# The last attention layer's value products turned round: V stationary in two output halves, normalised probabilities

**Trace summary.** The page is one execution under the profiler, slowest core; times in us unless marked ns, Lnnn a source line. Parts: engine busy times, 40 slices in busy tenths (PEclk is TensorE's granted clock), DMA queues, the critical chain, the costliest instruction groups (busy, mean ns, idle before and its releaser), DMA issues.

```text
span 967.2 us, 21905 instructions
## 1 busy us (share of the span) xinstructions
PE 953.2 (99%) x8166; PEld 924.2 (96%) x8166; DVE 680.5 (70%) x1294; ACT 546.3 (56%) x1043; POOL 180.1 (19%) x215
## 2 busy tenths in 40 slices
PE   9999999999999999999999999999999999999997
PEld 8899989999999999899999999999989999999885
DVE  6799979777765557688676675567687867677543
ACT  6576775566654436667544554447684754454442
POOL 8000001643424443000111121120200011111000
PEclk9999999999999999999999999999999999999999
DMA  9835326465565557335767668683162566763651
GB/s 279 208 109 175 131 88 194 156 203 190 178 215 186 201 178 191 116 88 149 201 180 198 173 178 217 193 212 117 45 212 73 142 186 183 198 185 119 207 181 59
DMA packets 206192, 161.81 MB, mean 167 GB/s; under 512 B 8703, under 2 KB 193636, under 8 KB 206118
## 3 DMA queue, kind: packets, MB, share of 16 engines
q1 hardware_dynamic: 202816, 153.83, 52.5%
q0 software_dynamic: 2880, 6.59, 3.5%
q10 hardware_dynamic: 422, 0.37, 0.1%
HBM read 158.67 MB, written 2.10 MB: 166 GB/s over the span
## 4 chain that ended last, share of the span: by engine, by line
PE 88%; DVE 8%; ACT 2%; issue 1%; DMA 1%; ACTq 0%; DVEq 0%
PE bank L676 25%; PE bank L678 25%; PE bank L677 25%; DVE w_lo L2112 3%; PE bank L1011 3%; PE bank L999 2%; PE bank L981 2%; PE bank L790 1%; ACT w_hi L1471 1%; DVE work L2328 1%; DVE work L2531 1%; DMA work<-final_norm_g_in 1%; PE bank L967 1%; PE bank L896 1%; ACT work L1669 1%
## 5 line engine op out<-in xcount | busy, mean ns | idle before, releaser
L2112 DVE TENSOR_TENSOR w_lo<-raw,w_hi 128x1024 fp32r<-128x1024 f32 (+2 forms) x302 | 358.6, 1192 | 169.2 <-ACT w_hi L1471 166.7
L676 PE MATMUL bank<-hh,w_hi 128*128 128x256 f32 x1360 | 383.8, 282 | 0.7 <-ACT work L1632 0.3
L677 PE MATMUL bank<-hl,w_hi 128*128 128x256 f32 x1360 | 380.3, 280 | 0.0
L678 PE MATMUL bank<-hh,w_lo 128*128 128x256 f32 x1360 | 380.3, 280 | 0.0
L1471 ACT ACTIVATE w_hi<-raw 128x1024 fp32r<-128x1024 f32 (+2 forms) x302 | 302.6, 1020 | 116.7 <-PE bank L678 115.7
L676 PEld LDWEIGHTS bank<-hh,w_hi 128*128 128x128 f32 x1360 | 255.9, 188 | 2.1 <-issue 1.1
L677 PEld LDWEIGHTS bank<-hl,w_hi 128*128 128x128 f32 x1360 | 255.9, 188 | 0.2
L678 PEld LDWEIGHTS bank<-hh,w_lo 128*128 128x128 f32 x1360 | 255.9, 188 | 0.0
L3081 POOL TENSOR_TENSOR hidl<-work,hidh 128x256 f32 (+1 forms) x76 | 82.4, 1084 | 339.8 <-ACT hidh L1782 339.8
L676 PE MATMUL bank<-hidh,w_hi 128*128 128x256 f32 x496 | 138.8, 280 | 0.2
L677 PE MATMUL bank<-hidl,w_hi 128*128 128x256 f32 x496 | 138.4, 279 | 0.0
(11 more groups left out here) (371 smaller groups left out, 1278.5 us busy)
## 6 DMA issues: line engine op xcount, KB each, us to landing
raw<-ffn_w_gu_in SPq DMA_DIRECT2D x88, 512.0 KB, 4.7
raw<-w_ff_in SPq DMA_DIRECT2D x64, 512.0 KB, 4.3
raw<-w_in_in SPq DMA_DIRECT2D x24, 512.0 KB, 5.9
raw<-ffn_w_down_in SPq DMA_DIRECT2D x44, 256.0 KB, 3.4
raw<-b_w_in_in SPq DMA_DIRECT2D x14, 512.0 KB, 6.1
raw<-ffn_w_down_in SPq DMA_DIRECT2D x16, 384.0 KB, 4.2
raw<-a_w_qkv_in SPq DMA_DIRECT2D x10, 512.0 KB, 4.5
raw<-ffn_w_down_in SPq DMA_DIRECT2D x16, 320.0 KB, 3.4
```

The costliest lines, as they stand in the source:

```text
L676: pe.matmul(o, ah, bh, start=start, stop=False)
L677: pe.matmul(o, ah, bl, start=False, stop=False)
L678: return pe.matmul(o, al, bh, start=False, stop=stop)
L2112: dve.tensor_tensor(tile_view(w_lo, n), raw_view(n), tile_view(w_hi, n).bitcast(F32), ALU.subtract)\
```

**Timings so far.**

| | before |
|---|---|
| median of 3 executions | 969.66 us (969.14 to 970.08) |
| the profiled execution, and its span | 969.01 us, 967.2 us |
| busy, share of the span: PE / PEld / DVE / ACT / POOL | 99% / 96% / 70% / 56% / 19% |
| chain that ended last, by engine | PE 88%, DVE 8%, ACT 2%, issue 1%, DMA 1% |
| granted TensorE clock | 0.998 |

**Task.**

```python
def nsa_mixer(h, w_in, cmp_pos, cmp_w1, cmp_w2, w_o, rel_table):
    ...
    gates = jax.nn.sigmoid(proj[..., ATTN_WIDTH + 6 * kvw:].astype(jnp.float32))
    ...
    o_cmp = jnp.einsum('bhgsc,bchd->bshgd', p_c.astype(h.dtype), vc)
    ...
        s = jnp.where((dist >= 0)[:, :, None], s, NEG_INF_2)      # selected branch
        p = jax.nn.softmax(s, axis=-1)
        return jnp.einsum('bhgqk,bhqkd->bqhgd', p.astype(vg.dtype), vg)
    ...
    o_win = banded_attention(q, k_win, v_win, B_WINDOW, rel_table, None)

    o = gates[..., 0:1] * o_cmp + gates[..., 1:2] * o_slc + gates[..., 2:3] * o_win
    return o.reshape(B, S, ATTN_WIDTH) @ w_o
```

**Patch.**

`branch_values` takes the place of `values` in the last layer: V (64 columns) is stationary and the transposed probabilities of two heads (256 columns) move, into one half of the output's partitions for each head of a pair. Its output is already in columns. The probabilities are multiplied by gate over row sum before the transposes (`normalise_branch`, on DVE, after all of the unit's exponentials), so that both branches of a tile add up in one PSUM bank; ACT copies that bank once for each tile and group (`take_branches`). `branch_columns` adds the copies with the identity stationary. The units run tile by tile, both branches of a tile in succession, and the orders on TensorE, DVE and ACT are moved to suit.

```diff
         for g in range(2):
-            for w in range(2):
-                for t in range(NT):
+            for t in range(NT):
+                for w in range(2):
                     u = dict(name=("slc", "win")[w], t=t, ...
...
+        NORMAL = [n for n, u in enumerate(UNITS) if u["name"] != "swa"]
...
             def transposes(u, groups=(0, 1, 2, 3)):
-                    if u in BY_FEATURE:
-                        pe.wait_ge(p_normal, 2 * BY_FEATURE.index(u) + k // 2 + 1)
+                    if u in NORMAL:
+                        pe.wait_ge(p_normal, 2 * NORMAL.index(u) + k // 2 + 1)
                     else:
                         pe.wait_ge(p_ready, 4 * u + k + 1)
...
+            def branch_values(u):
+
+                U = UNITS[u]
+                if U["first"]:
+                    open_bank(V_BANK, acc_read(U["g"], U["t"]))
+                out = psum[V_BANK]
+                C = U["nk"] // P
+                for k in (0, 2):
+                    pe.wait_ge(pt_ready, 4 * u + k + 2)
+                    for c in range(C):
+                        for e in range(2):
+                            h = PAIRS[k + e]
+                            mm = pe.matmul(out[HD * e:HD * e + HD, P * (h // 2):P * (h // 2) + 2 * P],
+                                           U["v"](h, c), PT[:, h:h + 3:2, c, :], start=(U["first"] and k == 0 and c == 0),
+                                           stop=(not U["first"] and k == 2 and c == C - 1))
+                close_bank(mm, f"V{u}", V_BANK)
...
                     def branch_columns(g, b):
-                        for c in range(2):
-                            for t in range(NT):
-                                pe.wait_ge(acc_done, 2 * g + t + 1)
-                                at = T * c + P * t
-                                heads = slice(4 * b + 2 * c, 4 * b + 2 * c + 2)
-                                pe.matmul(psum[bank][:, at:at + P], y_acc[g][t][:, heads, :].rearrange("p a b -> p (a b)"),
-                                          ident[:, :], start=(c == 0 and t == 0), stop=False)
+                        out = psum[bank][:, :].rearrange("p (c t q) -> p c t q", c=2, t=NT)
+                        for t in range(NT):
+                            pe.wait_ge(*acc_read(g, t))
+                            pe.matmul(out[:, :, t, :], ident[:, :], y_acc[g][t][:, 2 * b:2 * b + 2, :],
+                                      start=(t == 0), stop=False)
...
+            def take_branches(g, t):
+
+                u = FIRST_UNIT["nsa"] + 4 * g + 2 * t + 1
+                act.wait_ge(*filled[f"V{u}"])
+                act.activation(y_acc[g][t], psum[V_BANK][:, :].rearrange("p (c q) -> p c q", c=4), ACT.Copy).then_inc(v_read, 1)
...
             def finish(u):
-                if "branch" in U:
-                    g48 = gate48[:, U["t"], 24 * U["g"] + U["branch"]:24 * U["g"] + U["branch"] + 22:3]
-                    step(dve.tensor_tensor(rinv[:, 0, :], rinv[:, 0, :], g48, ALU.mult))
-                    settled()
...
-                if "branch" in U and not U["first"]:
-                    acc_n[0] += 1
-                    dve.tensor_tensor(acc, acc, y_tmp[:, :, :], ALU.add).then_inc(acc_done, 1)
-                    dve.wait_ge(acc_done, acc_n[0])
+
+            def normalise_branch(u):
+
+                U = UNITS[u]
+                dve.wait_ge(p_ready, 4 * u + 4)
+                r = rinv[:, u % 2, :]
+                step(dve.reciprocal(r, ssum[:, u % 3, :]))
+                settled()
+                g48 = gate48[:, U["t"], 24 * U["g"] + U["branch"]:24 * U["g"] + U["branch"] + 22:3]
+                step(dve.tensor_tensor(r, r, g48, ALU.mult))
+                settled()
+                for half_of in range(2):
+                    heads = slice(4 * half_of, 4 * half_of + 4)
+                    s = s_buf[u % 2][:, heads, 0:U["nk"]]
+                    dve.tensor_tensor(s, s, r[:, heads].unsqueeze(2).broadcast_to([P, 4, U["nk"]]), ALU.mult)\
+                       .then_inc(p_normal, 1)
...
-                    soften(9)
-                    scale("vwinT", n + 8, 0, 1, ahead=2)
-                    keys_low(1, scaled_at("kwin"), 17)
-                    scale("nq4", n + 9, 1, ahead=2)
-                    values_in_rows(1, 0)
-                    prefetch(n + 11)
-                    query_low(4, 19)
-                    soften(10)
-                    prefetch(n + 12)
                     dve.wait_ge(g48_e, 1)
...
-                    finish(8)
+                    keys_low(1, scaled_at("kwin"), 17)
+                    scale("vwinT", n + 8, 0, 1, ahead=2)
+                    normalise_branch(8)
+                    scale("nq4", n + 9, 1, ahead=2)
+                    soften(9)
+                    values_in_rows(1, 0)
+                    query_low(4, 19)
                     scale("nq5", n + 10, 0, ahead=2)
+                    soften(10, (0, 1))
+                    normalise_branch(9)
+                    soften(10, (2, 3))
...
+                    normalise_branch(12)
                     soften(13)
                     compressor_low(1)
                     prefetch(n + 20)
 
+                    normalise_branch(13)
                     soften(14)
-                    finish(12)
                     prefetch(n + 22)
 
+                    normalise_branch(14)
                     soften(15)
-                    finish(13)
                     prefetch(n + 24)
...
-                    finish(14)
+                    normalise_branch(15)
...
                     prefetch(ST["wo1"] + 3)
-                    finish(15)
                     compressed_low(0)
```

More of the change, by code:

```diff
@@ L230, in build_program @@
         s9 = ExitStack()
-        y_rows = sb("y_rows", [P, NT, HU, HD], where=s9)
+        y_late = sb("y_late", [P, NT, 4, P], where=s9)
         c_vals = sb("compressed_values", [P, 2, HU, HD], where=s9)
@@ L364, in build_program @@
         v2 = area(work, 22400, 2, NT, P)
-        y_acc = [[area(work, 12160, HU, HD), area(work, 17792, HU, HD)],
-                 [y_rows[:, t, :, :] for t in range(NT)]]
-        y_tmp = area(work, 12672, HU, HD)
+        y_acc = [[area(work, 12160, 4, P), area(work, 17792, 4, P)],
+                 [y_late[:, t, :, :] for t in range(NT)]]
         c_hid = area(work, 13184, 2, 2, 2 * NC)
@@ L439, in build_program @@
         v_read = sem("values_read")
-        acc_done = sem("branches_summed")
         b1_ev = sem("bias1_evacuated")
@@ L559, in build_program, with acc_read @@
         C_COLUMNS = [[5, 4], [6, 7]]
+        def acc_read(g, t):
+            return v_read, LAST_UNIT["swa"] + 1 - len(BY_FEATURE) + 2 * g + t + 1
         def v_bank(u):
@@ L578, in build_program @@
                "sq0", "sq1", "sq2", "sq3", "sk", "sv", "sq4", "sq5", "sq6", "sq7",
-               "nq0", "nq1", "nq2", "nq3", "kslc", "vslc", "kwin", "vwin", "nq4", "g48", "nq5", "nq6", "nq7",
+               "nq0", "nq1", "nq2", "nq3", "kslc", "vslc", "g48", "kwin", "vwin", "nq4", "nq5", "nq6", "nq7",
                "ck", "cv", "xo1", "xo3_first", "xo3"]
@@ L1238, in _ @@
                     to_rows("g48", 2, 0, 48, 7, sc["g48T"], (g48_e, 1))
+                    projected(8, 0, "vwinT")
+                    projected(9, 1, "nq4")
+                    pe.wait_ge(*ev["kwin"])
                     paired_scores(9)
-                    projected(8, 0, "vwinT")
+                    to_rows("vwin", 1, 0, P, 0, sc["vwinT"])
                     transposes(8, (0, 1))
-                    projected(9, 1, "nq4")
+                    projected(10, 0, "nq5")
                     transposes(8, (2, 3))
-                    to_rows("vwin", 1, 0, P, 0, sc["vwinT"])
-                    pe.wait_ge(*ev["kwin"])
                     paired_scores(10)
                     pe.wait_ge(*ev["vslc"])
[L1249 to L1253, removed]
+                    branch_values(8)
+                    projected(11, 0, "kcmp")
+                    transposes(9)
                     paired_scores(11)
-                    values(9)
-                    projected(11, 0, "kcmp")
+                    pe.wait_ge(*ev["vwin"])
+                    branch_values(9)
                     transposes(10, (0, 1))
@@ L1261, in _ @@
                     transposes(10, (2, 3))
-                    pe.wait_ge(*ev["vwin"])
-                    values(10)
+                    branch_values(10)
                     projected(13, 0, "nq6")
@@ L1269, in _ @@
                     paired_scores(12, (0,))
-                    values(11)
+                    branch_values(11)
                     pe.wait_ge(*ev["nq7"])
@@ L1340, in _ @@
                     transposes(12, (2, 3))
-                    values(12)
+                    branch_values(12)
                     compressor(3)
@@ L1351, in _ @@
                     compressor(7)
-                    values(13)
+                    branch_values(13)
                     transposes(14, (0, 1))
@@ L1364, in _ @@
                     transposes(14, (2, 3))
```

(61 more changed lines are left out.)

**Effect.** Run time went up by 3.1%.

| | before | after |
|---|---|---|
| median, us | 969.87 (969.14 to 970.08) | 1000.76 (996.73 to 1000.87) |
| ratio of the times, 95% interval | 1 | 1.0312 (1.0289 to 1.0335) |
| the profiled execution, and its span, us | 969.01, 967.2 | 996.73, 994.9 |
| PE busy in the span, us | 953.2 | 958.4 |
| granted TensorE clock, mean | 0.998 | 0.980 |

What follows compares the result with a forecast made beforehand. The prediction took TensorE to bound the kernel where the change acts. About 13 us would leave it, 7 lost to waits and 6 kept, giving 963.5 us, between 959 and 967.8.

Steps and rivals of the forecast that it cites:

- The saving in the value products: Value products on TensorE, over four units of each tile: V stationary halves the instructions, 11 us less.
- The saving in the column step: Column step on TensorE: its 32 instructions halve at 0.12 us apiece, another 2 us less.
- What DVE pays: On DVE, divisions and additions of 8.3 us go and sixteen multiplications of 15.3 us come: 7 us more.
- DVE has room for it: Between 660 and 700 us, DVE can take the new multiplication between the exponentials and the transposes.
- 7 us of the saving as lost to waits: From 700 us on, TensorE waits for normalised probabilities and weight splits; of 13 us saved, 7 lost and 6 kept.
- The way to the other side: Transposes wait about 2 us at eight units, weight splits slip: 16 us against 13 saved, near 972.5 us; slower 0.06.
- The clock: TensorE where the change acts: taken as busy at full clock; no loss of clock was counted.

**Why the prediction was wrong.**

**Main cause.** The change puts a DVE step, which needs all of a unit's exponentials, between the exponentials and the transposes. With that step left out, and the transposes waiting only for their own exponentials, the kernel took 976.75 us instead of 1000.76: 24 of the 31 us. TensorE's idle time in the stage fell from 24.7 to 12.4 us, and the time at the half clock from 34.1 to 13.6 us. About 13 of the 24 come back when TensorE alone no longer waits for the step: while the step went on working into a place of its own, the kernel took 986.78 us. The other 11 come back when the step leaves DVE's queue too. Without the step the kernel is still 6.8 us slower than before, where V stationary alone, in the old orders, had gained 5.4 us; these 12 us come with the rest of the change. Its new orders are likely to hold part of them, since moving two steps in the whole changed kernel (a drain earlier on DVE, a copy of the branches later on ACT) brought it to 987.52 us, 13 us back; how much of the 12 they hold was not shown.

**The saving in the value products: right.** The prediction took 11 us off TensorE; with V stationary alone, where it ran at full clock, the group fell from 22.7 to 12.6 us, and the kernel took 963.70 against 969.12 us.

**The saving in the column step: mis-sized.** It was counted as 2 us, on the ground that half as many instructions cost half as much. The new ones move 256 float32 columns, the old ones 128, both past 128 stationary columns; the new take 0.26 us apiece, the old 0.13 us: 1.03 us for four, 1.06 us for eight. Nothing was saved. The value products, also 256 columns wide, take 0.13 us apiece. Their neighbours write opposite halves of the output, which is the likely reason, though no run separated it from the narrower stationary block. The Trainium skill says in "TensorEngine Tiling (Array Packing)", Key Properties, that different tiles of the array can load and multiply in parallel; the trace agrees, with eight half-width instructions in 1.08 us beside four full-width ones in 1.03 us.

**What DVE pays: right in size, wrong in kind.** The multiplications took 14.6 us where 15.3 were forecast. But the prediction set DVE's added work against DVE's spare time, said that between 660 and 700 us "DVE has room for it", and counted 7 us of the saving as lost to waits, all of them later. In that stretch TensorE lost 9 us to pauses, while DVE was busy for 24.7 of 40 us; over the whole stage it lost 22.5 us, and up to 17 us more to the clock. What counts is the order in which each engine meets its waits. DVE stood 10.3 us at the head of the new step until ACT's exponentials came, and in one unit ACT stood 2.5 us for a product of TensorE with half of that unit's exponentials behind it. This is the step of the prediction that failed: the room was read from a busy share, and the wait for a whole unit's exponentials had no price.

**The way to the other side: half seen.** Eight waits of 2 us before the transposes, 16 us in all, were named as the strongest way to a slower kernel; the trace has six waits of 15.1 us in all. It was given too little chance (0.06 for any slower outcome), and its price of 972.5 us came out too low mainly because two things were left out: 7 us or so of waits elsewhere, and the clock.

**The clock: not in the sum.** Before, the granted clock was full throughout the stage, and the prediction carried that level over. After, 34.1 us of the stage ran at half, in stretches behind pauses: after the 3.2 us pause at 668.6 us the stretch from 672 to 676 us had 0.57, after the 4.4 us pause that ended at 746.8 us the one from 748 to 756 us had 0.50. With idle matmuls put into six pauses, the time at half clock fell to 13.6 us and the kernel to 991.70 us. The Trainium skill describes this in "TensorE: Matmul & The Clock Gate", HAM oscillation, for waits for a DMA: a long enough wait between two bursts of matmuls sends the clock back, so the next burst starts cold. The trace agrees, with waits for DVE and ACT in the DMA's place. By the spans, each us of added idle time cost about 1.7 us in the changed kernel (27.7 + 10 us over 22.5 us), and about 1.4 us with two steps moved (16.9 + 10 over 19.4), so the price differs with the pauses.

**What to carry to other kernels.**

Where an engine is 99% busy because others work ahead of it, price a new step by the wait that it inserts, not by its busy time: follow one unit through all queues, and ask which in-order queue now stands still and what lies behind it. A pause on TensorE can cost more than its length, here 1.4 to 1.7 times, since slowed work followed it. And keep a new wait as fine as the old one: waiting for half a unit's exponentials instead of all of them gave 10 us back (990.38 us), and moving the two steps gave 13, both of them more through the clock than through idle time.

**What the runs showed of the hardware.**

- A float32 product with 256 moving columns (two instructions in the trace) cost 0.26 us per instruction at full output width, and 0.13 us where neighbours with 64 stationary columns alternated between the two halves of the output partitions: a factor of two.
- Idle matmuls in six pauses made the kernel some 8 us faster, with 20.5 us less at the half clock.
- The length of a pause alone did not tell what followed. Without the normalising step, a pause of 1.60 us, up to 669.84 us, was followed by matmuls of 0.41 us where the same line took 0.28 us before it, and the granted clock was 0.50 from 670 to 672 us. In the changed kernel a pause of 1.81 us, up to 768.20 us, was followed by a granted clock of 1.00 up to 780 us. The timeline of TensorE in the run without the step:

```profile
665.44 0.28 PE L679 MATMUL bank<-hh,w_hi 128*128 128x256 f32 x1
...
669.84 0.55 PE L679 MATMUL bank<-hh,w_hi 128*128 128x256 f32 x1 [1.60 <-DVE work L2806]
670.62 0.41 PE L679 MATMUL bank<-hh,w_hi 128*128 128x256 f32 x1
```
